# Mixture-of-experts step on one core: the rows of the last two experts, instead of the last one, are added to their tokens by TensorE

### Which function is being tuned?

```python
out = jnp.zeros(hf.shape, jnp.float32)
for e in range(N_EXPERTS):
    ye = (jax.nn.silu(hf @ w_gate[e]) * (hf @ w_up[e])) @ w_down[e]
    out = out + combine[:, e:e + 1] * ye.astype(jnp.float32)
...
x = x + gt2 * moe(hf, w_router, b_router, w_gate, w_up, w_down)
...
y_prompt = rmsnorm(xp, g_final)
y_sample = rmsnorm(xs, g_final)
```

### Which lines change?

The rows of expert 14 are no longer scattered into `acc_scr`: they stay in SBUF like those of expert 15, with a `hot` matrix, a high and a low part of their own, and TensorE adds both experts' rows to each tile. The tiles of `acc_scr` are loaded once the scatters up to expert 13 are done and the low parts of all units but the last two are written, into parts of memory that the last units do not use. The down product of expert 15 goes into PSUM banks 0 and 1 (that of expert 14 stays in 5 and 6), and its inputs into `xgt_hi` and `xgt_lo`. On VectorE the hidden rows of expert 15 now follow the first of the last four low parts; on TensorE their transposes stand between the two halves of the down product of expert 14. TensorE sums the loaded rows and expert 14's rows of the first two tiles before it adds expert 15's rows to the first.

```diff
@@ -98,7 +98,7 @@
...
             xgt_lo = under.enter_context(nc.sbuf_tensor("xgt_lo", [P, KC, P], F32R))
-            hot = under.enter_context(nc.sbuf_tensor("hot", [P, T], F32R))
+            hot = [under.enter_context(nc.sbuf_tensor(f"hot{i}", [P, T], F32R)) for i in range(2)]
         region_b = sb("region_b", [P, 12288])
...
@@ -180,10 +180,11 @@
...
-        ya = carve(ring_a, 0, (NT, D))
+        ya = [ring_a[:, 2 * UNIT + t * D:2 * UNIT + (t + 1) * D] for t in range(NT - 1)] + [region_d[:, D:2 * D]]
         yo = carve(region_c, 7168, (NT, D))
         junk = carve(region_c, 2 * D, (D,))
-        row_hi, row_lo = slot_c[:, 1, 0, 0:D], slot_c[:, 1, 1, 0:D]
+        row_hi = [slot_c[:, 0, 0, 0:D], slot_c[:, 1, 0, 0:D]]
+        row_lo = [slot_c[:, 0, 0, D:2 * D], slot_c[:, 1, 1, 0:D]]
         iota_tok = region_b[:, 640:640 + T]
...
@@ -487,8 +488,12 @@
...
-            first = (0, 2, 5)[t % 3]
+            first = (2, 5, 0)[t % 3]
             return [first, first + 1], ps[0:TILES[t], first:first + 2, :]
+
+        def row_banks(i):
+
+            return ps[:, 0:2, :] if i else ps[:, 5:7, :]
...
@@ -668,7 +673,7 @@
...
                 load_unit(n)
-            sp.wait_ge(unit_lo, len(units))
+            sp.wait_ge(unit_lo, len(units) - 2)
             sp.wait_ge(ov_ok, 1)
...
@@ -686,8 +691,9 @@
...
             sp.wait_ge(ov_done, 1)
+            sp.wait_ge(xgt_ps, NE)
             for t in range(NT):
-                sp.dma_start(ya[0:TILES[t], t, :], acc_scr[t * P:t * P + TILES[t], :]).then_inc(rows_in[t], 16)
+                sp.dma_start(ya[t][0:TILES[t], :], acc_scr[t * P:t * P + TILES[t], :]).then_inc(rows_in[t], 16)
             for t in range(NT):
...
@@ -861,7 +867,7 @@
...
             g.tensor_copy(iota_tok, tok_tmp).then_inc(tok_ok, 1)
-            for e in range(NE - 1 + XGS):
+            for e in range(NE - 2 + XGS):
                 if e < NE:
...
@@ -872,7 +878,7 @@
...
                     store(e - XGS, (e - XGS) % 2)
-            pool.wait_ge(y_store[0], 16 * (NE // 2))
+            pool.wait_ge(y_store[0], 16 * (NE // 2 - 1))
             pool.wait_ge(y_store[1], 16 * (NE // 2 - 1))
...
@@ -1141,13 +1147,12 @@
...
             rows_high(0)
-            for e in range(NE):
+            for e in range(NE - 1):
                 next_high()
...
                 next_high()
-                if e < NE - 1:
-                    rows_high(e + 1)
+                rows_high(e + 1)
                 next_high()
...
@@ -1155,10 +1160,24 @@
...
                     next_high()
-            act.wait_ge(unit_used, len(units))
-            act.wait_ge(w_slot_ok, NE)
-            s_.activation(row_hi.rearrange("p (h n) -> p h n", h=2), ps[:, 5:7, :], ACT.Copy,
-                          scale=w_slot[:, NE - 1:NE]).then_inc(y_act, 1)
+            next_high()
+            silu(NE - 1)
+            next_high()
+            next_high()
+            act.wait_ge(ht_ps, NE)
+            s_.activation(xgt_hi[:, 0:GC, :], ps[:, 4, :].rearrange("p (k c) -> p k c", k=DE // P), ACT.Copy)\
+              .then_inc(ht_ok, 1)
+            next_high()
+
+            def row_high(i):
+                e = NE - 2 + i
+                act.wait_ge(unit_used, unit_no[("down", e, 1)] + 1)
+                act.wait_ge(w_slot_ok, e + 1)
+                s_.activation(row_hi[i].rearrange("p (h n) -> p h n", h=2), row_banks(i), ACT.Copy,
+                              scale=w_slot[:, e:e + 1]).then_inc(y_act, 1)
+
+            row_high(0)
+            row_high(1)
...
@@ -1474,35 +1493,45 @@
...
+            def down_half(e, c, hi, lo, first):
+                n = unit_no[("down", e, c)]
+                pe.wait_ge(unit_lo, n + 1)
+                w_h = hi_slot(n).rearrange("p (k n) -> p k n", k=2)
+                w_l = lo_slot(n).rearrange("p (k n) -> p k n", k=2)
+                for k in range(2):
+                    for x, w in ((hi, w_h), (lo, w_h), (hi, w_l)):
+                        for h in range(2):
+                            ins = mm(ps[:, first + h, :], x[:, 2 * c + k, :], w[:, k, h * DE:(h + 1) * DE],
+                                     start=(c == 0 and k == 0 and x is hi and w is w_h),
+                                     stop=(c == 1 and k == 1 and w is w_l))
+                ins.then_inc(unit_used, 1)
+
             def down(e):
...
                 for c in range(2):
-                    n = unit_no[("down", e, c)]
-                    pe.wait_ge(unit_lo, n + 1)
-                    w_h = hi_slot(n).rearrange("p (k n) -> p k n", k=2)
-                    w_l = lo_slot(n).rearrange("p (k n) -> p k n", k=2)
-                    for k in range(2):
-                        for x, w in ((act_hi, w_h), (act_lo, w_h), (act_hi, w_l)):
-                            for h in range(2):
-                                ins = mm(ps[:, 5 + h, :], x[:, 2 * c + k, :], w[:, k, h * DE:(h + 1) * DE],
-                                         start=(c == 0 and k == 0 and x is act_hi and w is w_h),
-                                         stop=(c == 1 and k == 1 and w is w_l))
-                    ins.then_inc(unit_used, 1)
+                    down_half(e, c, act_hi, act_lo, 5)
...
             keep_busy(1, 32)
-            for e in range(NE):
+            for e in range(NE - 1):
                 gate_up(e)
-                if e < NE - 1:
-                    xg_turn(e + 1)
+                xg_turn(e + 1)
                 if e + AHEAD < NE:
...
                 h_turn(e)
-            down(NE - 1)
+            gate_up(NE - 1)
+            pe.wait_ge(ht_lo_ok, NE - 1)
+            pe.wait_ge(y_act, NE - 2)
+            down_half(NE - 2, 0, act_hi, act_lo, 5)
+            h_turn(NE - 1)
+            down_half(NE - 2, 1, act_hi, act_lo, 5)
+            pe.wait_ge(ht_lo_ok, NE)
+            for c in range(2):
+                down_half(NE - 1, c, xgt_hi, xgt_lo, 0)
...
@@ -1540,31 +1569,38 @@
...
                 pe.wait_ge(rows_in[t], 32)
+                if t == 1:
+                    pe.wait_ge(row_lo_ok, 1)
                 if t == 2:
-                    pe.wait_ge(row_lo_ok, 1)
+                    pe.wait_ge(row_lo_ok, 2)
                 if t >= 3:
...
                 for h in range(2):
-                    mm(ps[0:n, banks[h], :], ident[0:n, 0:n], ya[0:n, t, h * 512:(h + 1) * 512], start=True, stop=False)
-
-            def last_expert(t):
+                    mm(ps[0:n, banks[h], :], ident[0:n, 0:n], ya[t][0:n, h * 512:(h + 1) * 512], start=True, stop=False)
+
+            def add_rows(t, i):
                 n, banks = TILES[t], sum_banks(t)[0]
-                pe.wait_ge(hot_ok, 1)
-                pe.wait_ge(y_act, NE)
+                pe.wait_ge(hot_ok, i + 1)
+                pe.wait_ge(y_act, NE - 1 + i)
                 for h in range(2):
-                    mm(ps[0:n, banks[h], :], hot[:, t * P:t * P + n], row_hi[:, h * 512:(h + 1) * 512],
+                    mm(ps[0:n, banks[h], :], hot[i][:, t * P:t * P + n], row_hi[i][:, h * 512:(h + 1) * 512],
                        start=False, stop=False)
-                pe.wait_ge(row_lo_ok, 1)
+                pe.wait_ge(row_lo_ok, i + 1)
                 for h in range(2):
-                    ins = mm(ps[0:n, banks[h], :], hot[:, t * P:t * P + n], row_lo[:, h * 512:(h + 1) * 512],
-                             start=False, stop=True)
-                ins.then_inc(sum_ps, 1)
+                    ins = mm(ps[0:n, banks[h], :], hot[i][:, t * P:t * P + n], row_lo[i][:, h * 512:(h + 1) * 512],
+                             start=False, stop=(i == 1))
+                return ins
             keep_busy(4, 24)
+            for t in range(2):
+                sums_before(t)
+                add_rows(t, 0)
             for t in range(NT):
-                sums_before(t)
-                last_expert(t)
+                if t >= 2:
+                    sums_before(t)
+                    add_rows(t, 0)
+                add_rows(t, 1).then_inc(sum_ps, 1)
...
@@ -2054,8 +2090,7 @@
...
                 hidden(e)
-                if e < NE - 1:
-                    rows_low(e + 1)
+                rows_low(e + 1)
                 next_low()
...
@@ -2102,16 +2137,27 @@
...
-            for e in range(6, NE):
-                if e == NE - AHEAD:
+            for e in range(6, NE - 1):
+                i = e - (NE - AHEAD - 1)
+                if i in (0, 1):
                     dve.wait_ge(tok_ok, 2)
-                    v.tensor_scalar(hot[:, :], iota_tok, idx_t[:, 0:1], None, ALU.is_equal).then_inc(hot_ok, 1)
+                    v.tensor_scalar(hot[i][:, :], iota_tok, idx_t[:, 0:1], None, ALU.is_equal).then_inc(hot_ok, 1)
                 step(e)
-            dve.wait_ge(y_act, NE)
-            v.scalar_tensor_tensor(row_lo.rearrange("p (h n) -> p h n", h=2), ps[:, 5:7, :], w_slot[:, NE - 1:NE],
-                                   row_hi.bitcast(F32).rearrange("p (h n) -> p h n", h=2), ALU.mult, ALU.subtract)\
-             .then_inc(row_lo_ok, 1)
+            next_low()
```

(15 more changed lines are left out.)

### What did one profiled run look like?

How to read it: one execution, slowest core, us unless ns; L and a number is a source line. 1 busy time by engine, 2 the same in 40 slices (tenths; PEclk the granted TensorE clock), 3 DMA queues, 4 the chain that set the end, 5 groups by cost and what they waited for, 6 DMA issues and landing times.

```text
span 937.2 us, 13282 instructions
## 1 busy us (share of the span) xinstructions
PE 865.9 (92%) x5477; PEld 727.1 (78%) x5477; DVE 708.8 (76%) x943; ACT 414.7 (44%) x379; POOL 299.3 (32%) x177
## 2 busy tenths in 40 slices
PE   3899999989999999989999996899999999999983
PEld 3798888989988797889994556778887878777851
DVE  3529999999795996992013567789899988988847
ACT  5443232323246223251211123477677777777623
POOL 5344555736520110143310332113232444332010
PEclk9999999999999999999999996899999999999987
DMA  9988668412120140342446114689999999999932
GB/s 317 341 232 288 228 235 286 132 47 91 45 90 2 45 135 1 101 140 91 163 148 258 46 45 186 203 320 348 350 374 340 350 344 362 365 347 346 346 113 96
DMA packets 76538, 194.41 MB, mean 207 GB/s; under 512 B 7972, under 2 KB 49060, under 8 KB 66093
## 3 DMA queue, kind: packets, MB, share of 16 engines
q1 hardware_dynamic: 71245, 182.19, 54.8%
q0 software_dynamic: 5088, 10.99, 4.4%
q10 hardware_dynamic: 144, 0.38, 0.1%
HBM read 185.41 MB, written 16.47 MB: 215 GB/s over the span
## 4 chain that ended last, share of the span: by engine, by line
PE 42%; DVE 33%; DMA 12%; ACT 5%; issue 4%; SPq 2%; POOL 1%; POOLq 0%; DVEq 0%; ACTq 0%
PE ps L1284 16%; DVE ps L1685 13%; PE ps L1272 6%; DVE slot_c L1853 6%; PE ps L1372 6%; DMA ring_a<-in_w_up 5%; PE ps L1466 5%; DMA ring_a<-in_w_gate 4%; PE ps L1489 2%; DVE slot_a L1853 2%; SPq L538 2%; ACT slot_c L1080 2%; PE ps L1316 1%; DVE region_d L1743 1%; DMA region_b<-in_w_ada 1%
## 5 line engine op out<-in xcount | busy, mean ns | idle before, releaser
L756 POOL TENSOR_TENSOR w_lo<-ring_a,w_hi 128x2048 fp32r<-128x2048 f32 x28 | 132.0, 4716 | 251.3 <-ACT w_hi L941 251.3
L1853 DVE TENSOR_TENSOR slot_c<-ring_a,slot_c 128x2048 fp32r<-128x2048 f32 x72 | 164.0, 2288 | 22.5 <-ACT slot_c L1080 22.1
L1284 PE MATMUL ps<-hm_hi,w_hi 128*128 128x272 f32 x720 | 151.8, 292 | 7.7 <-ACT region_c L980 4.0
L1080 ACT ACTIVATE slot_c<-ring_a 128x2048 fp32r<-128x2048 f32 x72 | 137.2, 1916 | 46.3 <-DMA ring_a<-in_w_gate 26.4
L1284 PE MATMUL ps<-hm_lo,w_hi 128*128 128x272 f32 x720 | 148.6, 288 | 0.0
L1284 PE MATMUL ps<-hm_hi,w_lo 128*128 128x272 f32 x720 | 148.6, 289 | 0.0
L1685 DVE SCALAR_TENSOR_TENSOR ps<-region_b,rt,ps 128x512 f32<-128x512 f32 x208 | 137.6, 744 | 0.0
L1284 PEld LDWEIGHTS ps<-hm_hi,w_hi 128*128 128x128 f32 x720 | 112.4, 189 | 22.9 <-issue 18.6
L1466 PE MATMUL ps<-slot_c,xgt_hi 128*128 128x512 f32 x384 | 126.8, 400 | 1.3 <-DVE slot_c L1853 1.3
L1284 PEld LDWEIGHTS ps<-hm_lo,w_hi 128*128 128x128 f32 x720 | 113.2, 189 | 0.0
L1284 PEld LDWEIGHTS ps<-hm_hi,w_lo 128*128 128x128 f32 x720 | 112.8, 190 | 0.0
(11 more groups left out here) (333 smaller groups left out, 1444.4 us busy)
## 6 DMA issues: line engine op xcount, KB each, us to landing
ring_a<-in_w_gate SPq DMA_DIRECT2D x32, 1024.0 KB, 7.9
ring_a<-in_w_up SPq DMA_DIRECT2D x32, 1024.0 KB, 8.5
ring_a<-in_w_down SPq DMA_DIRECT2D x32, 1024.0 KB, 7.3
ring_a<-in_w_in SPq DMA_DIRECT2D x24, 1024.0 KB, 7.1
region_c<-in_w_ada SPq DMA_DIRECT2D x20, 1024.0 KB, 5.6
ring_a<-in_w_conf_o SPq DMA_DIRECT2D x4, 1024.0 KB, 6.3
ring_a<-in_w_lru_o SPq DMA_DIRECT2D x4, 1024.0 KB, 5.1
region_d<-in_w_ada SPq DMA_DIRECT2D x3, 1024.0 KB, 12.9
```

Source lines behind the costliest of these rows:

```text
L756: g.tensor_tensor(w_lo[:, q % 2], raw[split_at[q] % 2], w_hi[:, q % 2].bitcast(F32), ALU.subtract)\
L1080: s_.activation(hi_slot(n), raw_slot(n), ACT.Copy).then_inc(unit_hi, 1)
L1284: ins = mm(ps[:, bank(n) + h, 0:HALF], w[:, q % 2, k, m * P:(m + 1) * P], x[:, k, h * HALF:(h + 1) * HALF], start=(k == 0 and w is w_hi an ...
L1853: v.tensor_tensor(lo_slot(n), raw_slot(n), hi_slot(n).bitcast(F32), ALU.subtract).then_inc(unit_lo, 1)
```

### How fast was the old version?

| what | value |
|---|---|
| median of 3 runs | 941.74 us (940.17 to 942.42) |
| span of the profiled execution | 937.2 us |
| PE / PEld busy | 865.9 us (92%) / 727.1 us (78%) |
| DVE / ACT / POOL busy | 708.8 (76%) / 414.7 (44%) / 299.3 us (32%) |
| DMA | 194.41 MB, mean 207 GB/s |

### Faster or slower?

The kernel needs nearly the same time, 0.48% less.

| kernel | median of 20 runs | lowest to highest |
|---|---|---|
| before | 941.84 us | 939.37 to 945.91 |
| after | 938.16 us | 933.15 to 943.08 |

The ratio of after to before is 0.9952, with a 95% interval of 0.9935 to 0.9968: by it the kernel is 4.5 us faster, between 3.0 and 6.1; the two medians differ by 3.7 us.

What follows compares the result with a forecast made beforehand. Two chains, expert 14's scatter with load and expert 15's down product, bounded the first sum. The product ends 5 us earlier, part goes back to filler and two tiles' sums: -2.4 us, 939.3 us, range 937.7 to 941.8.

Steps and rivals of the forecast that it cites:

- The two chains nearly tied: Ahead of the first tile's sum, expert 14's scatter and load (908.17 us) and expert 15's down product end almost together.
- The earlier down product at full clock: On TensorE, expert 15's down product starts at 895.0, not 897.76 us, and takes 5.6 us instead of 8.0.
- What goes back: On TensorE, the second tile's sums stand ahead of the first tile's end for 2.7 us that nothing needs yet.
- The first sum: The first tile's sum, with expert 15's four matmuls, is complete at about 908.8 instead of 911.15 us.
- The step that failed: VectorE's chain over five tiles behind the first sum is unchanged, so the whole kernel gains 2.4 us, to 939.3 us.
- within 0.3%: Outcome for the whole kernel's time, given chance 0.55, against 0.37 for faster by over 0.3% and 0.08 for slower.
- The other side that was feared: TensorE's clock falls before expert 15's down product, staying low longer; takes back 2.4 us and more, ending at 943.0 us.

### Why was the prediction right in its mechanism and wrong in the outcome it called likeliest?

**The cause of the gain.** Two chains ran to the sum of the first tile and ended about a microsecond apart: expert 14's scatter (6.9 us) with the load of the sums behind it (3.8 us), and expert 15's down product, which started late and ran mostly at half clock (8.0 us). The change takes the scatter away and starts the product earlier, at full clock; only both together gain. With the new order alone, and the scatter kept, the kernel took 1.003 (0.9993 to 1.0067) of the time before; with expert 14's rows added by TensorE alone, in the old order, 1.0053 (1.0021 to 1.0084); with the scatter simply left out of the kernel before, 0.9986 (0.9957 to 1.0016). With both parts, 0.9952 (0.9935 to 0.9968), and 0.9962 (0.9936 to 0.9988) when timed again on another occasion. In the traces the stretch from the start of VectorE's low part of the last up unit (expert 15's) to its first operation on the first tile went from 28.8 and 28.4 us to 26.4 and 26.0 us: of the measured 3.6 to 4.5 us, 2.0 to 2.8 are shown to come from here. That stretch is called the end below.

**The two chains nearly tied.** It was said that taking the scatter away alone is worth little and that both chains must get shorter. Right: the three partial kernels above were slower than before or no different. The distance was 0.92 us, the time for which TensorE waited for the load once it had nothing else to do (1.02 us in a second trace). One detail was off: the prediction let the second chain end with expert 15's scaled rows, a little over 2 us behind the start of the filler (24 short matmuls that only keep TensorE busy). With the scatter left out TensorE went from the filler straight into the sums and waited for no rows.

**The earlier down product at full clock.** It was said that the hidden rows move ahead, that the down product starts some 2.7 us earlier, and that with about 1 us of idle time ahead of it TensorE keeps its full clock and needs 5.6 us instead of 8.0. Right: it started 2.6 us earlier counted from the same event, after 0.99 us idle, the granted clock stayed at 1.00, and the 24 matmuls took 5.89 us (5.87 in a second trace).

**What goes back.** It was said that the sums of a second tile with expert 14's rows, 2.7 us, stand ahead of the first tile's last matmuls. Right in the trace: they took 1.72 + 0.47 + 0.46 = 2.65 us there, and with the first tile finished first the stretch was 23.4 us instead of 26.4. The time of that kernel, 0.996 (0.9933 to 0.9986), shows no gain of this.

**The first sum.** It was put at 908.8 us where the kernel before had 911.15. The trace has 912.14 us, in an execution that reached the start of the end 3.43 us later than the one before: 908.7 us, right to 0.1 us. Some of its terms were off by up to 0.3 us and cancelled: the down product took 5.89 us and not 5.6, the two tiles with expert 14's rows 5.35 us and not 5.56.

**The step that failed** is the last: that the sum of the end, -2.4 us or 0.25%, is all that the time moves, so that "within 0.3%" was the likeliest outcome. Whatever else might move the time was put at nothing without a reason. The measured time moved by 0.48% (0.32 to 0.65), the second time by 0.38% (0.12 to 0.64). At 941.8 us that is 4.5 and 3.6 us (3.7 us between the medians of the first comparison), of which the end holds 2.0 to 2.8. The median of 938.16 us lies inside the range given, 937.7 to 941.8, but in its lower part.

**What stays open** is the other 1 to 2.5 us. It is not in the end and not behind it (26.0 us in both kernels). What lies ahead is more than 880 us that the change leaves as they are, apart from one more operation of VectorE, and they vary between executions by more than the missing part: the end began between 880.7 and 888.5 us in the eight traces. Not all of this comes from the weight stream of the experts, as VectorE's first low part of their weights already started at anything between 542.8 and 545.0 us. That the change makes the stretch ahead faster does not show: the end began at 880.7 to 885.8 us in the four traces with the old order and at 880.9 to 888.5 us in the four with the new one. The kernel before timed against itself came out at 0.9984 (0.996 to 1.0007), 1.5 us off with nothing changed. And in other kernels, too, the time moved by another amount than the end of their one trace: with expert 14's rows added in the old order the time rose by 5.0 us (2.0 to 7.9) and the end by 1.8; with the first tile finished first the time fell by 3.8 us (1.3 to 6.3) and the end by 5.4. So a rest of this size may be the limit of such a comparison; that it is this has not been shown.

**The other side that was feared**, the clock falling before expert 15's down product for longer than before, did not come with the change. With half of the change it fell at another place: with the new order and the scatter kept, TensorE idled 5.90 us in front of the sums, the granted clock fell to 0.50, and the first tile's sums took 5.01 us instead of 2.93.

### What carries over to other kernels?

Where two chains end within a microsecond of each other, undoing one is worth that microsecond at most, and can cost: here one half of the change made no difference that shows and the other was 0.5% slower, while the whole was 0.5% faster. Look in the chain of waits for the one that ended last, then work out when the next one would have ended; the idle time of the engine on which both meet, here 0.92 us, tells the distance. And compare two traces from a common event on, not by their spans: here the spans differed by 0.9 us one way while the end had moved 2.5 us the other. A change of 2 to 3 us in the end of a kernel of 940 us is near what timing can tell: the same kernel against itself came out 1.5 us off.

### What did the runs show of the hardware?

A pause of TensorE in front of its last work cost twice here, in the wait and in the clock behind it: 5.90 us of idle time took the granted clock from 1.00 to 0.50 of the full speed, from 2.4 to 1.2 GHz, and four float32 matmuls that took 1.98 us at full clock took 3.78. Two short pauses were enough as well: in the kernel before TensorE waited 1.33 us, made four transposes in 0.66 us and waited 2.15 us more, and the down product behind that began at 0.50. After 0.99 us of idle time in the changed kernel the clock stayed at 1.00. The Trainium skill, "TensorE: Matmul & The Clock Gate", section "What's actually happening", says that a gate passes half of the pulses when the engine has been idle and all when it is busy; the trace agrees, with 0.50 and 1.00.

The accumulating scatter of expert 14's rows, 128 rows of 4 KB, took 6.92, 6.50 and 5.99 us to land with no weights in flight. The Trainium skill, "DMA: Bandwidth & Descriptors", section "Anatomy of one DMA — SWDGE (gpsimd) path", fits a DMA that GpSimd issues by 2.0 us and its bytes at 436 GB/s, by which 512 KB would take 3.2 us, an estimate. The scatter took about twice as long, and for it the measurement decides. A plain load of the same size, the first of five issued by the SP queue one after the other, took 3.84, 3.62 and 3.76 us.
